# Last two feed-forward items split by output column, their result kept with tokens on partitions, and the last three items stored in two pieces

### Which function is being tuned?

```
u2  = rms_norm(x, norm2_g) * (1 + scale2) + shift2
hdn = square(relu(u2 @ w_ff1))        # 1024 -> 4096
x   = x + gate2 * (hdn @ w_ff2)       # 4096 -> 1024
```

### What does the change do?

The last two items of ff2 now hold four rows each by 256 columns of either side: one item has columns 0 to 255, the other columns 256 to 511. Columns 0 to 255 end in bank 0; the last item accumulates in bank 3, and its sum is added to what bank 0 holds of columns 256 to 511. Each of the last three items comes in two DMAs, the last one cut at three quarters, the other two at half. TensorE turns `x1` and a spread copy of `gate2` to tokens on partitions in `rows_of_own`, behind the f1 panels, and ScalarE copies them to SBUF. The turn of the result is gone; the output has tokens on partitions and is stored in two DMAs.

```diff
-                if n < NS - 1:
+                if n < NS - HALVED:
                     sp.dma_start(wraw[q][:], stream[n]).then_inc(landed[q], 16)
                 else:
-                    half = PE_ELEMS // 2
-                    sp.dma_start(wraw[q][:, 0:half], stream[n, :, 0:half]).then_inc(landed[q], 16)
-                    sp.dma_start(wraw[q][:, half:], stream[n, :, half:]).then_inc(end_landed, 16)
+                    cut = PE_ELEMS // 4 * (3 if n == NS - 1 else 2)
+                    sp.dma_start(wraw[q][:, 0:cut], stream[n, :, 0:cut]).then_inc(landed[q], 16)
+                    sp.dma_start(wraw[q][:, cut:], stream[n, :, cut:]).then_inc(rest_landed[n - NS + HALVED], 16)
...
-            sp.wait_ge(out_ready, 1)
-            sp.dma_start(out, obuf[:]).then_inc(out_stored, 16)
-            sp.wait_ge(out_stored, 16)
+            for m in range(2):
+                sp.wait_ge(out_ready, m + 1)
+                sp.dma_start(out[m], obuf[:, m]).then_inc(out_stored, 16)
+            sp.wait_ge(out_stored, 32)
...
                 A.activation(hdn[:, j % 2], relu[:], ACT.Square).then_inc(hdn_ready, 1)
+                if j == 0:
+                    act.wait_ge(end_rows, 1)
+                    A.copy(x1t[:].rearrange("p m c -> p (m c)"), ps[:, 1, :])
+                    A.copy(g2t[:].rearrange("p m c -> p (m c)"), ps[:, 2, :]).then_inc(end_rows_copied, 1)
...
+            V.tensor_copy(gspread[:], spread(gate2)).then_inc(gate2_spread, 1)
...
+            dve.wait_ge(end_rows_copied, 1)
+            dve.wait_ge(panel_done, DONE[nth("ff2", 14)])
+            for m in range(2):
+                link(V.tensor_tensor(obuf[:, m], ps[:, BANKS["ff2"], m * COLS:(m + 1) * COLS], g2t[:, m], ALU.mult))
+                ins = V.tensor_tensor(obuf[:, m], obuf[:, m], x1t[:, m], ALU.add)
+                if m == 0:
+                    ins.then_inc(out_ready, 1)
+                else:
+                    link(ins)
             block_done(dve, "ff2")
-            dve.wait_ge(turned, TURN["f3"] + 1)
-            for n in range(2):
-                half = slice(n * PN // 2, (n + 1) * PN // 2)
-                V.tensor_copy(ybuf[:, TURN["ff2"] % 2, half], ps[:, BANKS["ff2"], half]).then_inc(y_copied, 1)
-            for n in range(2):
-                dve.wait_ge(turned, TURN["ff2"] + n + 1)
-                for c in (2 * n, 2 * n + 1):
-                    for s in range(2):
-                        d = 4 * s + c
-                        last = V.scalar_tensor_tensor(out=obuf[:, d, :], in0=end_square(c)[:, s * OWN:(s + 1) * OWN],
-                                                      scalar=gate2[:, d:d + 1], in1=x1[:, d, :], op0=ALU.mult,
-                                                      op1=ALU.add)
-            last.then_inc(out_ready, 1)
+            link(V.tensor_tensor(last_part[:], ps[:, 3, 0:COLS], g2t[:, 1], ALU.mult))
+            V.tensor_tensor(obuf[:, 1], last_part[:], obuf[:, 1], ALU.add).then_inc(out_ready, 1)
...
+            def end_panel(m):
+
+                p = NP - 2 + m
+                q = PLACE[POS["w", p]]
+                item_landed(pe, POS["w", p])
+                for k in range(PK):
+                    if k == PK - 2 + m:
+                        pe.wait_ge(rest_landed[m + 1], 16)
+                    for side in range(2):
+                        c0 = (2 * k + side) * COLS
+                        last = T.matmul(ps[side * OWN:(side + 1) * OWN, 3 * m, 0:COLS], hdn[:, (NFF - 1) % 2, PK + k, :],
+                                        wraw[q][:, c0:c0 + COLS], start=m == 1 and k == 0, stop=k == PK - 1)
+                last.then_inc(panel_done, 1)
+
+            def rows_of_own():
+
+                pe.wait_ge(gate2_spread, 1)
+                for bank, src in ((1, x1), (2, gspread)):
+                    for d in range(DC):
+                        side, c = divmod(d, DC // 2)
+                        last = T.matmul(ps[side * OWN:(side + 1) * OWN, bank, c * P:(c + 1) * P], src[:, d, :], ident,
+                                        start=True, stop=True)
+                last.then_inc(end_rows, 1)
...
             for n in range(1, 4):
                 pair_panel("f1", n, u2)
+            rows_of_own()
...
-            ff2(NFF - 1, range(4))
-            for n in range(2):
-                pe.wait_ge(y_copied, TURN["ff2"] + n + 1)
-                if n == 0:
-                    pe.wait_ge(turn_read, TURN["ff2"])
-                for c in (2 * n, 2 * n + 1):
-                    last = T.transpose(end_square(c), ybuf[:, TURN["ff2"] % 2, c * P:(c + 1) * P], ident)
-                last.then_inc(turned, 1)
+            ff2(NFF - 1, range(2))
+            for m in range(2):
+                end_panel(m)
```

More of the change, by code:

```diff
@@ L129 @@
 RING = 7
+HALVED = 3
+COLS = PN // 2
 WARM = 5
@@ L324, in block_kernel @@
     ones_r = at("ones_r", 207, [P, 2], F32R)
-    obuf = xown
+    obuf = at("obuf", 199.125, [P, 2, COLS])
+    gspread = at("gspread", 191.125, [P, DC, OWN])
+    x1t = at("x1t", 193.125, [P, 2, COLS])
+    g2t = at("g2t", 201.125, [P, 2, COLS])
+    last_part = at("last_part", 195.125, [P, COLS])
     ident = cst[:, Z_ID:Z_ID + P]
@@ L379, in block_kernel @@
         landed = [sem(f"place{k}_landed") for k in range(len(wraw))]
-        end_landed = sem("end_landed")
+        rest_landed = [sem(f"rest{i}_landed") for i in range(HALVED)]
         frow_stored = sem("frow_stored")
@@ L494, in block_kernel @@
         hdn_ready = sem("hdn_ready")
+        gate2_spread = sem("gate2_spread")
+        end_rows = sem("end_rows")
+        end_rows_copied = sem("end_rows_copied")
         out_ready = sem("out_ready")
@@ L502, in u_square @@
             return part[:, 2 * r:2 * r + 2, 256 * c:256 * c + 256]
-        def end_square(c):
-            return ps[:, 6 - c // 2, c * P:(c + 1) * P]
         def turned_square(n):
@@ L1367, in pair_panel @@
                     row = 2 * n + k
-                    if p == NP - 1 and k == 1:
-                        pe.wait_ge(end_landed, 16)
+                    if p == NP - HALVED and k == 1:
+                        pe.wait_ge(rest_landed[0], 16)
                     for side in range(2):
@@ L1752, in lay_out @@
             name, sides, _ = BLOCKS[b]
-            nk = PK // len(sides)
-            wide = np.stack([w[name][k0 * P:(k0 + nk) * P, c0:c0 + PN].reshape(nk, P, PN) for c0 in sides], axis=1)
+            nk, width = PK // len(sides), PN
+            if i >= NP - 2:
+                k0, nk, width = FF // P - PK, PK, COLS
+                sides = tuple(c0 + (i - NP + 2) * COLS for c0 in sides)
+            wide = np.stack([w[name][k0 * P:(k0 + nk) * P, c0:c0 + width].reshape(nk, P, width) for c0 in sides],
+                            axis=1)
             items[n] = wide.transpose(2, 0, 1, 3).reshape(P, PE_ELEMS)
@@ L1793 @@
     args = [nc.dram_tensor(f"in_{k}", maps[0][k].shape, F32, kind="ExternalInput").ap() for k in _INS]
-    args.append(nc.dram_tensor("out_own", (P, DC, OWN), F32, kind="ExternalOutput").ap())
+    args.append(nc.dram_tensor("out_own", (2, P, COLS), F32, kind="ExternalOutput").ap())
     block_kernel(nc, *args)
@@ L1799 @@
         own_out = np.asarray(r.results[core]["out_own"])
-        out[0, core::NCORES, :] = own_out.transpose(2, 1, 0).reshape(OWN, D)
+        out[0, core::NCORES, :] = own_out.reshape(2, 2, OWN, COLS).transpose(2, 1, 0, 3).reshape(OWN, D)
     return out
```

### What did one profiled run look like?

One profiled execution on the slowest core, in us unless ns is written; L12 is line 12 of the kernel. 1 busy time (PEld: TensorE's weight loads), 2 busy tenths in 40 slices (PEclk: granted clock), 3 DMA queues, 4 the chain that ended last, 5 costly groups with the idle time before them and its releaser, 6 DMA issues.

```text
span 350.7 us, 4405 instructions; the slowest of 8 cores (347.5 to 350.7 us)
## 1 busy us (share of the span) xinstructions
PE 322.5 (92%) x1797; PEld 183.3 (52%) x1797; DVE 155.6 (44%) x278; ACT 89.3 (25%) x172; POOL 12.1 (3%) x13
## 2 busy tenths in 40 slices
PE   4869999999999999989999999999793999999975
PEld 0437878776568733654477879862231333333311
DVE  4346565885988644488345526242206011010102
ACT  2543332415257631543212412020301000000000
POOL 0100000200000120022000000000000000000000
PEclk9989999999999999999999999999988788888888
DMA  7999999999999999999999999999999999999980
GB/s 202 292 337 348 340 346 335 271 327 334 333 333 344 335 352 336 346 335 347 343 336 298 344 315 334 337 342 351 345 348 340 339 351 315 332 335 340 353 263 34
DMA packets 17080, 112.97 MB, mean 322 GB/s; under 512 B 2167, under 2 KB 2679, under 8 KB 3876
## 3 DMA queue, kind: packets, MB, share of 16 engines
q1 hardware_dynamic: 16848, 112.38, 95.8%
q10 hardware_dynamic: 212, 0.32, 0.3%
HBM read 112.36 MB, written 0.33 MB: 321 GB/s over the span
## 4 chain that ended last, share of the span: by engine, by line
PE 77%; DMA 15%; DVE 3%; ACT 2%; issue 2%; SPq 1%; DVEq 0%; ACTq 0%
PE ps L1372 25%; DMA wraw<-in_stream 15%; PE ps L1322 11%; PE ps L1323 9%; PE ps L1324 9%; PE ps L1402 3%; PE ps L1308 2%; PE ps L1284 2%; PE ps L1413 2%; PE ps L1538 2%; PE ps L1601 1%; PE ps L1557 1%; PE ps L1496 1%; PE ps L1383 1%; PE ps L1559 1%
## 5 line engine op out<-in xcount | busy, mean ns | idle before, releaser
L954 DVE COPY ybuf<-ps 128x512 f32<-128x512 f32 x13 | 9.0, 690 | 70.4 <-PE ps L1372 69.1
L1322 PE MATMUL ps<-uhi,wparts 128*128 128x512 f32 (+1 forms) x96 | 36.3, 378 | 3.0 <-DVE ulo L925 3.0
L1372 PE MATMUL ps<-wraw,hdn 128*64 128x512 f32 x128 | 35.7, 704 | 2.5 <-DMA wraw<-in_stream 2.5
L1372 PE MATMUL ps<-wraw,ust 128*64 128x512 f32 x160 | 37.0, 596 | 0.0
L1372 PE MATMUL ps<-wraw,u 128*64 128x512 f32 x128 | 35.4, 717 | 1.7 <-issue 1.7
L1323 PE MATMUL ps<-ulo,wparts 128*128 128x512 f32 (+1 forms) x96 | 34.2, 357 | 0.0
L1324 PE MATMUL ps<-uhi,wparts 128*128 128x512 f32 (+1 forms) x96 | 34.2, 356 | 0.0
L876 DVE TENSOR_TENSOR wparts<-wraw,wparts 128x512 fp32r<-128x512 f32 x40 | 28.1, 731 | 6.5 <-ACT wparts L659 6.3
L659 ACT CAST wparts<-wraw 128x512 fp32r<-128x512 f32 x40 | 23.2, 618 | 25.2 <-DMA wraw<-in_stream 17.0
L1322 PEld LDWEIGHTS ps<-uhi,wparts 128*128 128x128 f32 x96 | 18.1, 189 | 14.4 <-issue 10.9
L1372 PEld LDWEIGHTS ps<-wraw,u 128*64 128x64 f32 x128 | 10.8, 161 | 24.1 <-issue 24.1
(11 more groups left out here) (281 smaller groups left out, 483.0 us busy)
## 6 DMA issues: line engine op xcount, KB each, us to landing
wraw<-in_stream SPq DMA_DIRECT2D x103, 1024.0 KB, 22.7
xT<-in_xT SPq DMA_DIRECT2D x4, 512.0 KB, 8.3
wraw<-in_stream SPq DMA_DIRECT2D x2, 512.0 KB, 28.8
stage<-toeplitz_rows SPq DMA_DIRECT2D x2, 256.0 KB, 24.4
out_own<-xown SPq DMA_DIRECT2D x1, 256.0 KB, 2.0
cst<-in_cst SPq DMA_DIRECT2D x1, 230.0 KB, 4.2
oh<-in_oh ACTq DMA_DIRECT2D x1, 181.6 KB
stage<-toeplitz_rows SPq DMA_DIRECT2D x2, 64.0 KB, 21.4
```

Source lines behind the costliest of these rows:

```text
L954: V.tensor_copy(ybuf[:, e % 2, :], ps[:, BANKS[b], :]).then_inc(y_copied, 1)
L1322: T.matmul(o, ah, bh, start=start, stop=False)
L1372: last = T.matmul(ps[side * OWN:(side + 1) * OWN, BANKS[b], :], st[:, row if k0 is None else k0 + k, :], wraw[q][:, c0:c0 + PN], start=row ...
```

### What were the times without the change?

| what | before |
|---|---|
| median of 3 runs | 353.44 us |
| profiled execution, its own time | 352.38 us |
| span of the slowest core (core 5) | 350.7 us |
| spans of the 8 cores | 347.5 to 350.7 us |
| granted clock, median of cores 0 to 3, of cores 4 to 7 | 0.974, 0.942 |
| TensorE busy | 322.5 us (92%) |
| VectorE, ScalarE busy | 155.6 us, 89.3 us |
| DMA moved | 112.97 MB, 322 GB/s mean |

### What was predicted before the run?

TensorE's backlog from the f1 panels, late stream waits and the tail were taken to set the end: +4.2 - 2.46 - 1.7 - 0.1 = about 0, taken as -0.4 us for higher-clock cores, giving 353.0 us, between 351.2 and 354.9.

### Faster or slower?

Run time stayed within half a per cent, down by 0.31%.

| what | before | changed |
|---|---|---|
| median | 353.43 us (22 runs) | 352.52 us (22 runs) |
| ratio to before, 95% interval | | 0.9969 [0.9955, 0.9984] |
| profiled execution, its own time | 352.38 us | 354.16 us |
| span of its slowest core | 350.7 us (core 5, clock 0.943) | 352.0 us (core 0, clock 0.929) |
| TensorE busy | 322.5 us | 327.5 us |

The changed kernel is 0.3% faster, 0.9 us by the medians. Timed again in a later set, both kernels on one chip, it gave 1.0004 [0.9961, 1.0047]: this interval holds the first ratio and 1 as well, so the gain is shown by the first set alone.

A forecast was written before the change was run, and what follows sets the result against it.

The forecast's parts named there:

- TensorE has a backlog, and waits only near the end: From the f1 panels on TensorE never idles before 330 us; behind 334 us it waits for the stream, 2.46 us.
- strongest way to a slower time: Unprofiled waits under 2.46 us or a lower clock let most of 4.2 us reach the end: 355.2 us; slower, chance 0.19.
- cores at a higher clock absorb more and gain a little: Cores at a higher clock have more waits to absorb the added TensorE work and gain a little; forecast takes -0.4 us.
- The shorter tail, 1.7 us and perhaps 0.1: Behind the last matmul two 0.42 us VectorE operations remain: 1.7 us saved, perhaps 0.1 us on the smaller store.
- The turning at 4.2 us: `rows_of_own`, 16 float32 matmuls of 128 columns added to TensorE, estimated at 4.2 us at clock 0.81.
- Its last matmul ends about 1.7 us later: At TensorE's end: waits of 2.46 us absorb part of the added 4.2 us, so the last matmul ends 1.7 us later.
- The earlier pieces bring little: In the end items of the stream, earlier pieces bring little, as TensorE is behind the stream and no longer waits.

### Why was the prediction right in its time, and where its steps missed?

The prediction said 353.0 us, within 0.5% of before; 352.52 us was measured, 0.9 us less than before (ratio 0.9969, 0.9955 to 0.9984). That the time came so near is in part luck. For the core that the prediction was read from, at a mean granted clock of 0.943, its terms add up to about 0. The core at 0.945 in the changed kernel's profile spans 3.0 us less (347.7 against 350.7 us), and the median of 83 cores at 0.941 to 0.949 is 1.8 us under that of four cores of before (348.4 against 350.2). The kernel gained only 0.9 us, as mostly other, slower cores set its end.

**Main cause.** Two nearly equal terms stand against each other. The chain behind the last matmul is 1.8 us shorter (5.1 to 3.3 us from its end to the end of the span), since the result is kept with tokens on partitions and needs no turn at the end. For that TensorE turns `x1` and `gate2` behind the f1 panels, 2.65 us. Where a core has waits for the weight stream, these take up the turning and the shorter tail is gained; where it has none, the turning reaches the end. Runs showed both. With the turning left out, cores at a mean granted clock of 0.932 to 0.935 took 348.2 us in place of 350.3; done twice, 352.6. With the turning alone added to the kernel before, the cores of this kind went from 349.85 to 352.3 us, those at 0.965 to 0.977 only from 349.6 to 349.7. The whole change then moves the first kind to 350.3 us (0.45 more than before) and the second to 348.45 (1.15 less). The time is that of the slowest of eight cores, and depends on which kinds a run has. In the set that gave 0.9969 more than half of the cores were of a third kind, at 0.941 to 0.949 (83 of 152); of the kernel before only those four are on record. In the later set neither kernel had a core there, and the ratio was 1.0004 (0.9961 to 1.0047).

**"TensorE has a backlog, and waits only near the end": right, but for one kind of core.** The prediction read it from one core at clock 0.943 with 2.46 us of waits. In the same execution the cores at 0.965 to 0.979 waited 8.0 to 10.9 us in all. Cores at 0.933 can have had hardly any wait, since 2.45 of the 2.65 us went through them. The prediction's strongest way to a slower time, that fewer waits are there to absorb, was thus real for these cores; it did not carry the kernel, because the shorter tail made up for most of it. That cores at a higher clock absorb more and gain a little was right, 1.15 us.

**The shorter tail, 1.7 us and perhaps 0.1: right.** It measured 1.8 us on the slowest cores of the two profiles, with two VectorE operations of 0.42 us behind the last matmul, and 1.7 us between kernels with and without it on cores at one clock.

**The turning at 4.2 us: too large; it took 2.65.** The estimate came from sixteen matmuls with a stationary side of 128x128, 3.8 us at clock 1.00. By the clock alone, 0.81, that would be 4.7 us and not 4.2; the prediction does not say where the difference went. The turning's stationary side is 128x64. Per trace entry, of which a float32 matmul has two, the wide group took 118 ns at clock 1.00, with the weight loads busy for 3.78 of the 3.90 us around it. The turning took 2.65 us / 32 = 83 ns at about 0.81, hand-over to and from it included, and where it was done twice the second one added 73 ns an entry. The kernel before had a nearer row, with 64 stationary and 128 moving columns at clock 0.99 to 1.00:

```profile
L1402 PE MATMUL ps<-wraw,g_st 128*64 128x128 f32 x192 | 11.4, 275 | 0.0
```

That is 59 ns an entry, over 0.81 73 ns, so 2.3 us for 32 entries (an estimate), half of what the wide group gives by the same working. The Trainium skill, "TensorE: Matmul & The Clock Gate", section "LDWEIGHTS (loading the stationary operand)", says that a load's time goes by the columns of the stationary operand and not by its rows; the direction of these numbers agrees. That the load is what sets the time of an entry was not tested by itself.

**"Its last matmul ends about 1.7 us later": wrong; on the core at this clock it took less time, by the same term and by one more.** Between the first f0 matmul and the end of the last, a core at clock 0.943 took 75.13 us before and one at 0.945 takes 74.29 us now, 0.84 us less. Besides 1.55 us less turning, removing a wait also removed the restart behind it: 2.33 us for an item begun behind a wait, 2.13 us in an unbroken run, so the three waits were worth about 3.1 us and not 2.46 (an estimate: 0.2 us for each). The two terms give 2.65 - 3.1 = -0.45 us; the other 0.4 us is not accounted for. The core that set the end in the profiled execution of the changed kernel took 75.57 us there.

**"The earlier pieces bring little": right.** With the last three items of the stream sent as before (the last one in two halves, the other two whole), cores at 0.932 to 0.935 took 350.6 us against 350.3, and none of four such cores had a wait for the stream. At the higher clock, where TensorE does wait (2.4 us in the end panels of one core), cores took 347.7 us without the pieces and 348.45 with them: no gain there either, rather a cost, whose cause is open.

What stays open is the share of each term in the kernel's own time: with the turning left out, cores at the lower clock gained 2.1 us, but the ratio to before was 0.9968 (0.9932 to 1.0004), as with it. With the turning twice it was 1.0027 (0.9988 to 1.0065), clear of the changed kernel's first set but not of its later one (up to 1.0047).

### What carries over to other kernels?

Work moved from the tail of a kernel to its middle is free only on cores that still wait there (here 0.1 us of 2.65 was seen at 0.965 to 0.977, and 2.45 at 0.932 to 0.935), so read the waits of every core, at each clock, before counting on them. Moving it into a gap that all cores have helps more: with the turning in TensorE's wait for the norm the kernel was at 0.9958 of before (0.9919 to 0.9998), all five of its counted runs under all seven of the changed kernel on the same chip, although half of the turning outlasted its gap. Take the cost of a matmul group from one that has the same stationary width as well as the same moving columns: here such a row stood in the page before and gave 2.3 us for the 2.65 measured, where the wide one gives 4.7.

### What did the runs show of the hardware?

In both kernels below the granted clock was low when TensorE took up work around the norm of `x1`, whatever that work was. In the changed kernel core 0 idled there for 3.3 and 1.7 us, was at 0.81 from 268.0 to 270.9 us and at 0.50, the lower level of 1.2 GHz, from 271.5 to 278 us. With the turning put into that gap, where TensorE had idled for 1.51 us just before, the windows of core 2 (busy us of each engine, then clock, DMA share, GB/s) show the slow stretch under the turning instead:

```profile
266.57:269.40 2.83, 2.83 (x17) 2.50 (x17) 2.04 (x3) 0.60 (x1) 0.00 (x0) 0.50 0.95 313
269.40:270.00 0.60, 0.60 (x4) 0.52 (x4) 0.00 (x0) 0.00 (x0) 0.00 (x0) 0.63 1.10 396
270.00:271.70 1.70, 1.70 (x19) 1.58 (x19) 0.99 (x3) 0.57 (x2) 0.00 (x0) 0.81 1.08 390
```

That is why the eight matmuls on `x1` took 2.88 us there while the eight on `gate2` took 1.78, and f0's first 40 entries behind them took 10.60 us, where two cores of the changed kernel on that chip took 12.26 and 12.34.

The other lowered level seen is 0.81. In the kernel before, cores 4 to 7 were at 0.81 or 0.82 between 262 and 320 us and cores 0 to 3 at 0.94, while all eight had been at 1.00 from 100 to 200 us. The Trainium skill, "TensorE: Matmul & The Clock Gate", section "Seeing it yourself", states a limit that takes a whole die to 13/16, which is 0.81, once three of its cores run dense matmuls. The level agrees.
